# A macaron decoder block on 8 cores: zero matmuls at the start, tile-wise first pieces, row factors on VectorE

## The edit

`SILU_AT` is {4: 0, 8: 1, ...}: at piece 4 the chunk 0. PPC is 4, HEAD 2.

1. TensorE first runs eleven matmuls of zeros (`WARM`) from the cleared tile `k_lo` into bank 7, once GpSimd has cleared it.
2. In pieces 1 to 3 ScalarE rounds tile by tile (512 columns), each tile behind its own tile of x, and TensorE waits tile by tile.
3. The first row factors are made by VectorE alone: a first guess by integer shift and subtraction from 0x5F3759DF and three Newton steps. The first table that ScalarE loads is that of SiLU.
4. ScalarE's squares of x stand behind the rounding of piece 7; VectorE takes the low part of piece 7 ahead of the factors and `hidden` of chunk 0. The rows of x are fetched behind slab 3, the fourth, not behind slab 2.

```diff
@@ block_program
         def rounded(p):
-            if p == 0:
-                return tile_rounded, 2
-            return hi_made, SPLITS_BEFORE[p]
+            return (tile_rounded, 2 * p + 2) if p < 2 * HEAD else (hi_made, SPLITS_BEFORE[p] + 1 - 2 * HEAD)
@@ sync
             for s in range(HEAD, SLABS):
-                if s == HEAD + 1:
+                if s == HEAD + 2:
                     for b in range(2):
                         sp.dma_start(x[:, b, :], x_rows[b]).then_inc(rows_landed[b], 16)
-                if s == HEAD + 2:
                     sp.dma_start(cst[:, :], table).then_inc(table_landed, 16)
@@ tensor
             def products(p, terms):
-                if p:
+                if p >= 2 * HEAD:
                     pe.wait_ge(*rounded(p))
                 for dst, hi, lo, cols, first, _ in terms:
-                    if p == 0:
-                        h_wait(0, cols.start // N)
-                        pe.wait_ge(tile_rounded, cols.start // N + 1)
+                    if p < 2 * HEAD:
+                        h_wait(0, 2 * p + cols.start // N)
+                        pe.wait_ge(tile_rounded, 2 * p + cols.start // N + 1)
...
+            pe.wait_ge(k_cleared, 1)
+            for i in range(WARM):
+                pe.matmul(bank[:, 7, :], k_lo[:, 0, 0:P], k_lo[:, :, :].rearrange("p a n -> p (a n)"), start=True,
+                          stop=True)
...
-                    if c == 0 and i:
-                        h_wait(0, 2 * i + 1)
@@ scalar
-            nc.scalar.activation(warm[:, :], vec[:, 0:1], ACT.Copy)
-            for k in range(2):
-                act.wait_ge(tile_landed[k], 16)
+            nc.scalar.activation(warm[:, :], vec[:, 0:1], ACT.Silu)
+            for k in range(4 * HEAD):
+                i, cols = k // 2, slice(k % 2 * N, (k % 2 + 1) * N)
+                if i == 0:
+                    act.wait_ge(tile_landed[k], 16)
+                elif k % 2 == 0:
+                    act.wait_ge(*landed(i))
                 h_hi(0, k, x_cols(k), slice(0, 2 * P))
-                nc.scalar.activation(w_hi[:, 0, k * N:(k + 1) * N], raw_piece(0)[:, k, :], ACT.Copy)\
-                  .then_inc(tile_rounded, 1)
-            for i in range(1, 4):
-                act.wait_ge(*landed(i))
-                for k in (2 * i, 2 * i + 1):
-                    h_hi(0, k, x_cols(k), slice(0, 2 * P))
-                split_hi(i)
+                nc.scalar.activation(w_hi[:, i, cols], raw_piece(0)[:, k, :] if i == 0 else raw_piece(i)[:, cols],
+                                     ACT.Copy).then_inc(tile_rounded, 1)
             for p in range(UP1, DOWN1):
                 c, i = (p - UP1) // PPC, p % PPC
-                if p == 2:
+                if p in SILU_AT:
+                    silu(0, SILU_AT[p], 0, 2, PPC * (SILU_AT[p] + 1) - 1)
+                split_hi(p + AHEAD)
+                if p == PPC - 1:
                     for b in range(2):
                         act.wait_ge(rows_landed[b], 16)
                         sum_squares(x[:, b, :], 0, 0, b, prob[:, :, :].rearrange("p a n -> p (a n)"))
-                if p == 3:
-                    square_root(0, 2)
-                if p in SILU_AT:
-                    silu(0, SILU_AT[p], 0, 2, PPC * (SILU_AT[p] + 1) - 1)
-                split_hi(p + AHEAD)
@@ vector
+            def first_factors():
+                dve.wait_ge(summed, 2)
+                v, y, t = (nt[:, j, 0:2] for j in range(3))
+                settle(nc.vector.tensor_scalar(v, ssq[:, 0, 0, :], 1.0 / D, EPS, ALU.mult, ALU.add))
+                settle(nc.vector.tensor_scalar(y.bitcast(I32), v.bitcast(I32), 1, None, ALU.logical_shift_right))
+                settle(nc.vector.tensor_scalar(y.bitcast(I32), y.bitcast(I32), -1, MAGIC, ALU.mult, ALU.add))
+                for last in (False, False, True):
+                    settle(nc.vector.scalar_tensor_tensor(out=t, in0=y, scalar=-0.5, in1=y, op0=ALU.mult, op1=ALU.mult))
+                    settle(nc.vector.tensor_tensor(t, t, v, ALU.mult))
+                    step = nc.vector.scalar_tensor_tensor(out=rs[:, 0, :] if last else y, in0=t, scalar=1.5, in1=y,
+                                                          op0=ALU.add, op1=ALU.mult)
+                    if not last:
+                        settle(step)
+                step.then_inc(factors_ready, 1)
...
-                if p in SILU_AT:
+                if p in SILU_AT and p > PPC:
                     hidden(0, SILU_AT[p], 0, 2)
                 weights(p)
-                if p == 3:
-                    row_factors(0, 2, 2)
+                if p == PPC:
+                    first_factors()
+                    hidden(0, 0, 0, 2)
```

More of the change, by code:

```diff
@@ L15 @@
 F32R = mybir.dt.float32r
+I32 = mybir.dt.int32
 ALU = mybir.AluOpType
@@ L35 @@
 EPS = 1e-6
+MAGIC = 0x5F3759DF
 NEG = -1e30
@@ L67 @@
 XW = 2 * P
+WARM = 11
 SILU_AT = {PPC * (c + 1): c for c in range(CHUNKS - 1)}
@@ L641, in square_root @@
             def square_root(e, cols):
-                act.wait_ge(var_ready, e + 1)
+                act.wait_ge(var_ready, e)
                 nc.scalar.activation(nt[:, 1, 0:cols], nt[:, 0, 0:cols], ACT.Sqrt).then_inc(root_ready, 1)
@@ L913, in split_lo @@
                     return
-                dve.wait_ge(*((tile_rounded, 2) if p == 0 else (hi_made, SPLITS_BEFORE[p])))
+                dve.wait_ge(*rounded(p))
                 if ring_free(p):
@@ L939, in rsqrt @@
                 rsqrt.roots += 1
-                dve.wait_ge(root_ready, rsqrt.roots)
+                dve.wait_ge(root_ready, rsqrt.roots - 1)
                 settle(nc.vector.reciprocal(y, r))
@@ L948, in _ @@
             rsqrt.roots = 0
+            def first_factors():
[12 more added lines that the diff above has]
+                step.then_inc(factors_ready, 1)
+                dve.wait_ge(factors_ready, 1)
+                rsqrt.roots = 1
             def row_factors(stage, n, blocks):
```

## The program it belongs to

```python
for l in range(DEPTH):                       # DEPTH 1, x is 1 x 1024 x 1024 float32
    x = x + 0.5 * swiglu(rms_norm(x, ffn1_norm), ffn1_w_gate, ffn1_w_up, ffn1_w_down)   # D_FF 2816
    h = rms_norm(x, mix_norm)
    p = h @ w_in                             # conv channels and q, k, v
    ...                                      # short convolution, windowed attention, gates
    x = x + merged @ w_out
    x = x + 0.5 * swiglu(rms_norm(x, ffn2_norm), ffn2_w_gate, ffn2_w_up, ffn2_w_down)

def rms_norm(x, w):
    return x * rsqrt(mean(x * x, axis=-1, keepdims=True) + EPS) * w
def swiglu(x, w_gate, w_up, w_down):
    return (silu(x @ w_gate) * (x @ w_up)) @ w_down
```

## Baseline

| | |
|---|---|
| runs before | 432.41 and 454.13 us |
| the profiled execution | 432.56 us, its span 430.8 us |
| spans of the 8 cores | 430.0 to 430.8 us, granted clock 0.998 to 1.000 |
| PE, PEld, DVE, ACT busy | 417.2, 345.6, 296.3, 260.0 us |
| chain that ended last | PE 86%, DMA 5%, DVE 3%, ACT 2%, issue 1% |

### Profiler output for the unedited kernel

The page is one execution under the profiler, slowest core; times in us unless marked ns, Lnnn a source line. Parts: engine busy times, 40 slices in busy tenths (PEclk is TensorE's granted clock), DMA queues, the critical chain, the costliest instruction groups (busy, mean ns, idle before and its releaser), DMA issues.

```text
span 430.8 us, 5746 instructions; the slowest of 8 cores (430.0 to 430.8 us)
## 1 busy us (share of the span) xinstructions
PE 417.2 (97%) x2090; PEld 345.6 (80%) x2090; DVE 296.3 (69%) x398; ACT 260.0 (60%) x374; POOL 8.3 (2%) x9
## 2 busy tenths in 40 slices
PE   4989999999999999999999999999999999999996
PEld 3768888888888888888899999896587788888885
DVE  2648555555555545546778697674799899999992
ACT  4687445544455335437955543464587998888781
POOL 0000000000000000000000110110000000000000
PEclk9999999999999999999999999999999999999999
DMA  7999998666668576565989999979999999999980
GB/s 222 316 342 350 335 340 291 183 181 171 177 174 254 176 208 194 168 189 164 209 259 290 286 293 272 286 227 287 263 306 343 344 339 348 348 347 346 301 292 24
DMA packets 16445, 112.48 MB, mean 261 GB/s; under 512 B 1952, under 2 KB 1952, under 8 KB 3488
## 3 DMA queue, kind: packets, MB, share of 16 engines
q1 hardware_dynamic: 15984, 111.03, 81.5%
q10 hardware_dynamic: 432, 1.08, 1.6%
HBM read 111.58 MB, written 0.52 MB: 260 GB/s over the span
## 4 chain that ended last, share of the span: by engine, by line
PE 86%; DMA 5%; DVE 3%; ACT 2%; issue 1%; SPq 1%; ACTq 0%; DVEq 0%
PE bank L340 23%; PE bank L336 23%; PE bank L337 23%; PE bank L354 12%; DMA raw<-w_slabs 5%; PE bank L368 3%; DVE w_lo L920 2%; PE bank L503 1%; ACT h L743 1%; DVE h L928 0%; DVE x L999 0%; ACT w_hi L625 0%; PE bank L480 0%; PE bank L479 0%; PE bank L475 0%
## 5 line engine op out<-in xcount | busy, mean ns | idle before, releaser
L920 DVE TENSOR_TENSOR w_lo<-raw,w_hi 128x1024 fp32r<-128x1024 f32 x158 | 192.5, 1245 | 48.0 <-ACT w_hi L625 47.0
L625 ACT ACTIVATE w_hi<-raw 128x1024 fp32r<-128x1024 f32 x157 | 164.4, 1060 | 90.0 <-PE bank L340 85.3
L336 PE MATMUL bank<-w_hi,h 128*128 128x512 f32 (+1 forms) x328 | 130.6, 400 | 6.7 <-DVE h L928 5.5
L337 PE MATMUL bank<-w_hi,h 128*128 128x512 f32 (+1 forms) x328 | 126.6, 388 | 0.0
L340 PE MATMUL bank<-w_lo,h 128*128 128x512 f32 (+1 forms) x328 | 91.9, 386 | 2.1 <-DVE w_lo L920 2.1
L336 PEld LDWEIGHTS bank<-w_hi,h 128*128 128x128 f32 x328 | 62.1, 189 | 20.1 <-DVE h L928 7.7
L340 PEld LDWEIGHTS bank<-w_lo,h 128*128 128x128 f32 x328 | 60.6, 188 | 15.8 <-DVE w_lo L920 3.3
L337 PEld LDWEIGHTS bank<-w_hi,h 128*128 128x128 f32 x328 | 62.3, 190 | 11.0
L336 PE MATMUL bank<-w_hi,g_hi 128*128 128x512 f32 x164 | 64.8, 395 | 0.0
L337 PE MATMUL bank<-w_hi,g_lo 128*128 128x512 f32 x164 | 63.9, 390 | 0.0
L340 PE MATMUL bank<-w_lo,g_hi 128*128 128x512 f32 x164 | 47.0, 389 | 0.0
(11 more groups left out here) (108 smaller groups left out, 238.9 us busy)
## 6 DMA issues: line engine op xcount, KB each, us to landing
raw<-w_slabs SPq DMA_DIRECT2D x93, 1024.0 KB, 8.1
more<-w_slabs SPq DMA_DIRECT2D x8, 1024.0 KB, 19.5
raw<-w_pieces SPq DMA_DIRECT2D x3, 768.0 KB, 10.4
x<-x_rows SPq DMA_DIRECT2D x2, 512.0 KB, 17.0
x<-biases ACTq DMA_DIRECT2D x2, 512.0 KB, 8.1
raw<-first SPq DMA_DIRECT2D x2, 384.0 KB, 4.2
out<-x SPq DMA_DIRECT2D x2, 256.0 KB, 4.2
cst<-table SPq DMA_DIRECT2D x1, 384.0 KB, 20.2
```

What stands on the lines that cost most here:

```text
L336: pe.matmul(dst, hi, w_hi[:, slot, cols], start=first, stop=False)
L337: pe.matmul(dst, lo, w_hi[:, slot, cols], start=False, stop=False)
L625: nc.scalar.activation(w_hi[:, ring(p), :], raw_piece(p), ACT.Copy).then_inc(hi_made, 1)
L920: nc.vector.tensor_tensor(lo, raw_piece(p), hi, ALU.subtract).then_inc(lo_made, 1)
```

## Timing with the edit

Change in run time: -0.44%.

The changed kernel takes 430.3 us (median of 12 runs, 430.01 to 431.69) against 432.4 us for the kernel before in the same session; the ratio is 0.9956, with a 95% interval of 0.9944 to 0.9968. In a later session the ratio of the same two kernels was 0.9945 (0.9932 to 0.9959). The gain is 0.4 to 0.6%, about 2 us. Disturbed executions, in which the cores of one die run at a lower clock (five of the eleven of the kernel before, 453.5 to 454.1 us), are left out of all times and ratios.

The account below looks back on a forecast made before the run. TensorE, busy 417.2 of 430.8 us, was taken to bound the kernel, so only losses at the start could be won. Start, piece 7 and the give-back put piece 8 2.1 us earlier: 432.5 - 2.1 = 430.4 us, range 428.9 to 432.4.

Parts of the forecast that it names:

- A gain at the start shifts everything behind it: Whole kernel: from 32 us the waits run almost wholly through TensorE's matmuls, so time won at the start should reach the end.
- 0.5 us stays of the start: Pieces 1 to 3: piece 1 starts near 10.75 instead of 11.65 us, piece 3 ends near 19.5 instead of 20.1; 0.5 us stays.
- The zeros: Piece 0: zero matmuls from about 1.4 us bring TensorE to full level, so it ends near 9.6 instead of 10.5 us.
- Piece 7 would no longer wait, and end 2.5 us earlier: Piece 7: its low part depends on slab 3 alone, so TensorE ends it near 30.7 instead of 33.2 us.
- Piece 8 would wait 0.5 us behind a SiLU at 29.3 us: Piece 8: rows of x land near 24.4 us, SiLU begins near 29.3, rounding ends near 31.2; gives back 0.5 us.
- The way to the other side: Start and piece 8: zeros overrun the first tile, late rows or a table load push SiLU and piece 8 beyond 33.4; 433.5 us.

## Looking back

### Why the prediction was right, and where a step missed

The main cause of the gain is one place in VectorE's list. In the kernel before, VectorE took the low part of piece 7 behind the product of chunk 0, which waits for SiLU, which waits for a table load and for the row factors; these wait for a square root that ScalarE reaches only when slab 3, the fourth of the slabs of weights, is there. TensorE, whose last matmuls of a piece (its low products) need the low part, stood idle for 0.95 to 1.71 us ahead of those of piece 7, near 32 us. With those two entries exchanged and nothing else, the kernel took 0.9966 of the time before (0.9950 to 0.9982), which by the middle values is three quarters of the gain of the changed kernel (0.9956; 0.9945 in its second session); put back in the changed kernel, the time went to 0.9986 of before. In the traces the exchange takes 1.67 us out of the stretch from the low products of piece 3 to those of piece 7 (12.55 us before, 10.88 with it; medians of eight cores).

- **A gain at the start shifts everything behind it.** Predicted from a chain that runs through TensorE's matmuls from 32 us on. Shown: from the low products of piece 8 to the end the kernel before took 395.8 us and the changed one 395.5. But it holds only for what reaches 32 us. The start alone (zeros and tile-wise rounding on the kernel before) brought piece 3 forward by half a microsecond and the time by nothing, ratio 0.9997 (0.9988 to 1.0005), because piece 7 was timed by slab 3: with or without the start, its low products began 7.6 us after ScalarE had got that slab. The prediction summed the start and the reordering without saying that the start is worth nothing by itself; in the changed kernel, with all parts together, the sum holds.
- **0.5 us stays of the start.** Predicted from tile-wise rounding that lets piece 1 start 0.9 us earlier, of which VectorE and ScalarE take some back. Piece 1 started 1.17 instead of 2.00 us after it came, and from its arrival to the low products of piece 3 the gain was 0.51 us (9.37 us before, 8.86 after). With zeros and tile-wise rounding taken out of the changed kernel it was 9.37 again.
- **The zeros.** The prediction gave them the earlier end of piece 0, near 9.6 instead of 10.5 us, and listed them as a first gain. Piece 0 did end earlier, at 10.2 instead of 11.1 us (medians), and it brought nothing on most cores: TensorE then waited 0.92 us for piece 1 (median, the same as before). With only the zeros taken out of the changed kernel, the stretch from the arrival of piece 1 to the low products of piece 3 took 8.88 us against 8.86. The 0.51 us belong to the tile-wise rounding.
- **Piece 7 would no longer wait, and end 2.5 us earlier.** Its low products started 2.3 us earlier (29.58 instead of 31.86 us, medians of eight cores), and TensorE waited for them on no core. The prediction had it hang on slab 3, which comes earlier in the changed kernel; the exchange did it with the slab in its old place too.
- **Piece 8 would wait 0.5 us behind a SiLU at 29.3 us.** This step missed. It put the arrival of the rows of x near 24.4 us; ScalarE began its squares at 22.8 to 23.4 us, and SiLU started at 27.84 us (median), 1.4 us earlier than before. TensorE waited for piece 8 on one core of eight, for 0.16 us, and there for the transfer of the slab, with SiLU at 27.76 us. In the second profile of the changed kernel one core had SiLU at 29.39 us and waited 0.72 us: the mechanism exists, the size was that of the late case.
- **The way to the other side** was zeros that overrun the first tile, and late rows or a table load that push SiLU beyond piece 8. The zeros did overrun on three cores of eight: TensorE began piece 0 1.47 to 1.85 us after ScalarE had begun its first tile, on the others 1.16. It cost nothing, as piece 1 was not there. No table load stood between the squares and SiLU, and the rows were not late in the first profile.

The sum was 2.1 us: 2.5 at piece 7, less nearly half a microsecond at piece 8 (its own figures for piece 8, 33.4 less 31.2, make 2.2). Measured in the traces it is 2.3 us at piece 7 and 2.4 us at piece 8, and in the times 2.1 us (432.4 less 430.3), and 2.4 us in the second session. That the time came out to a tenth is in part luck: the gain at piece 7 was put 0.2 us too high and a loss of 0.4 us at piece 8 was taken off that wasn't there.

Two table loads are gone between the squares and SiLU, which looks like a gain of 2.6 us on ScalarE. The Trainium skill, "ScalarE: Activation LUTs", section "What ACT_TABLE_LOAD costs", gives about 1283 ns for the load and some 1380 ns of draining. The trace agrees on the load (1.28 us), and charges nothing for the rest: SiLU starts 1.29 us after the load does. As long as TensorE came no earlier, it did not pay for them: with the exchange alone, both loads still in place and SiLU at 29.5 us, no core waited at piece 7, and one of eight was late at piece 8, by 0.3 us. Without the start, the early factors and the earlier slab changed nothing in the median core from the low products of piece 3 to those of piece 8 (13.60 us either way), and nothing that the times resolve.

With the start it is another matter. With zeros and tile-wise rounding alone, and slab 3 in its old place, ScalarE got that slab at 24.15 us (median) and TensorE began piece 6 15.7 us after piece 1 had come, as late as in the kernel before; in the changed kernel it was 21.05 us for the slab and 15.2 us for piece 6. So the half microsecond of the start needs the earlier slab to get past piece 6. The same holds for piece 8: with zeros and tile-wise rounding alone its rounding ended at 30.9 us, with SiLU at 29.1, and the changed kernel begins piece 8 at 30.5. By these rows the start and the exchange together, with slab and factors as before, would be little or no faster than the exchange alone; this is an estimate. Neither that kernel was run nor one with only the earlier slab or only the early factors.

### What to carry to other kernels

Where an engine works its list in order, look for an entry that waits for a long chain (transfer, sum, root, table, SiLU) and stands ahead of an entry that the bottleneck needs and whose inputs are there: exchanging the two cost nothing here and gave 1.7 us in the trace, where shortening the chain as well gave nothing in the median core as long as the start was the old one. A gain upstream of a wait that is paced by something else is worth nothing until that wait is gone. To find what paces it, look for an interval that is the same on all cores: here SiLU came 5.0 us after slab 3 on every core, whatever the start did. And try the parts together and apart. And with transfers that scatter by a microsecond from core to core, a difference of half a microsecond is read from intervals in the trace, over all cores, before it is read from the times.

### What the runs showed of the hardware

Matmuls of zeros moved TensorE to its upper level (2.4 GHz) as the real ones do: eleven of them took 4.1 to 5.1 us on the eight cores of the changed kernel, and the first real matmuls then followed each other every 0.23 us, also after 1.08 us of idle time. The granted clock did not show it: it reads 1.00 for 5 to 10 us in the kernel before, where matmuls of 512 columns follow every 0.43 us, the lower level (512 columns in 0.43 us is 1.2 GHz). The Trainium skill, "TensorE: Matmul & The Clock Gate", section "Wait — 56ns, not 53.3ns?", gives 426.7 ns cold and 215.7 ns warm for 512 columns; the trace agrees on the first and shows 226 to 235 ns for the second. So the level at the start is read from the spacing.

The level did not last through every gap. In the changed kernel with VectorE's order put back, TensorE of core 0 idled 2.04 us before piece 1, started at the upper level and fell to the lower about a microsecond later:

```profile
11.69 0.47 PE L336 MATMUL bank<-w_hi,h 128*128 128x512 f32 x1 [2.04 <-DVE h L929]
11.99 0.39 PE L337 MATMUL bank<-w_hi,h 128*128 128x512 f32 x1
...
13.16 0.63 PE L337 MATMUL bank<-w_hi,h 128*128 128x512 f32 x1
13.59 0.63 PE L336 MATMUL bank<-w_hi,h 128*128 128x512 f32 x1
```

Here the granted clock does show it, 0.76 over 10 to 15 us and 0.90 over 15 to 20. The core reached the low products of piece 3 1.3 us late (10.15 us after piece 1 came, the others 8.83 to 9.09), and so did core 4, after 1.87 us idle. Core 3 of the same profile idled 1.50 us and did not fall. Without zeros some cores were at the lower level in piece 1 too, as they had not yet left it: three cores of the run with the exchange alone for its first two to five matmuls (9.99 to 10.62 us instead of 9.37), and one core of the changed kernel without zeros and tile-wise rounding for its eight high products (11.20 us). On that one the granted clock read 1.00 over 10 to 15 us all the same. As the time is that of the slowest core, such a core sets it; in the two profiles of the changed kernel none did so. Whether the zeros make it rarer is left open: in the profiles it was 4 cores of 32 without them and 2 of 32 with them.
